# Modulation columns of the second model summed at the norms, the fourth layer's modulation products moved into a mixer

### What is the reference?

```python
mod = (c_act @ ada_w[l] + ada_b[l])[:, None, :]
sh1, sc1, g1, sh2, sc2, g2 = jnp.split(mod, 6, axis=-1)
h = _rmsnorm(x, norm_mix_w[l]) * (1 + sc1) + sh1
x = x + g1 * _mixer(h, ...)
h = _rmsnorm(x, norm_ffn_w[l]) * (1 + sc2) + sh2
x = x + g2 * _conv_ffn(h, ...)
```

### What was edited?

In the second model the columns of the modulation are summed in other pieces: for the third layer, columns 0 to 15 before the final norm of the first model, 16 to 31 between that norm's sum and the next, and 32 to 47 after the next. For the fourth layer, 0 to 15 stay ahead of the norm sum, 16 to 31 come after it, and 32 to 47 stay in attention, two at a step. The fourth layer's 24 pieces leave the third layer's FFN and go into the third layer's mixer: two after each of the nine steps of attention, and the last six one after each of the first mLSTM steps. In the first model, VectorE reads the gate columns 40 to 47 of the first layer before it makes the low parts of `h` and no longer after. In the MoE the end of the third layer's pieces is signalled before the last additions.

```diff
-MOD_PARTS = ((0, 2 * KB), (2 * KB, 5 * KB), (5 * KB, MODS))
+MOD_ENDS = (2 * KB, 4 * KB, 5 * KB, MODS)
...
TensorE:
-                fill(5)
                 for step in range(9):
                     if step < 8:
                         scores(step)
-
-                        modulation(5, MOD_PARTS[1][0] + 3 * step, MOD_PARTS[1][0] + 3 * step + 3)
+                        if li:
+                            if step == 0:
+                                fill(5)
+                            modulation(5, 4 * KB + 2 * step, 4 * KB + 2 * step + 2)
                         beside_attention(step)
...
             moe()
-            norm_sum()
             start_modulation()
             norm_sum()
+            fill(7)
+            modulation(7, 2 * KB, 4 * KB)
+            norm_sum()
+            modulation(7, 4 * KB, MODS)
             mixer2(0)
             norm_sum()
-            gate_modulation()
             ffn("u", 0, F0["conv0"])
             start_modulation()
             norm_sum()
+            fill(7)
+            modulation(7, 2 * KB, 4 * KB)
             mixer2(1)
             norm_sum()
-            gate_modulation()
             ffn("u", 1, F0["conv1"])
...
VectorE:
             def mixer2(li):
...
+                modulation(2 + li, 2 * KB, 4 * KB if li else MODS, 7)
+                pieces = iter(range(3 * ADA_PER_LAYER, 4 * ADA_PER_LAYER) if li == 0 else ())
+
+                def ada_next(count):
+                    for n in itertools.islice(pieces, count):
+                        ada_piece(n)
...
                 for step in range(9):
                     if 1 <= step:
                         normalised(step - 1)
                     if step < 8:
                         masked(step)
                     if step >= 2:
                         attended(step - 2)
-
-                modulation(2 + li, 1, 5)
+                    ada_next(2)
+                if li:
+                    modulation(3, 4 * KB, MODS, 5)
...
                     if step >= 3 and step % 2 == 1:
                         outputs((step - 3) // 2)
+                    ada_next(1)
+                if li == 0:
+                    ada_finish(3)
...
+                ada_finish(2)
                 add(EXPERTS - 1, range(4))
-                ada_finish(2)
...
             def conv_ffn(...)
                 for f in range(FFN_FB):
                     taps(f)
-                    for n in range(ADA_AT[f] if ada_layer is not None else 0):
-                        ada_piece(next(pieces))
...
             norm(scale_a[:, 1, :], h, "norm_mul")
+            modulation(0, 5 * KB, MODS, 7)
             split_h(1)
-            modulation(0, 2, 7)
             ffn(0, 1)
...
             split_h(5)
-            modulation(2, 2, 7)
-            conv_ffn(0, F0["conv0"], 3)
+            conv_ffn(0, F0["conv0"])
```

More of the change, by code:

```diff
@@ L17 @@
+import itertools
 from collections import Counter
@@ L570, in norm_sum, with modulation @@
                        inc="norm_sum" if kb == KB - 1 else None)
-            def modulation(b, j0=MOD_PARTS[0][0], j1=MOD_PARTS[0][1]):
+            def modulation(b, j0, j1):
                 for j in range(j0, j1):
@@ L576, in modulation @@
                     mm(bank[b][:, j:j + 1], ada_acc[:, piece, c:c + P], ones[:, 0:1],
-                       inc="mod_psum" if j + 1 in [end for _, end in MOD_PARTS] else None)
+                       inc="mod_psum" if j + 1 in MOD_ENDS else None)
             def start_modulation():
@@ L581, in start_modulation @@
                 fill(0)
-                modulation(0)
+                modulation(0, 0, 2 * KB)
             def gate_modulation():
                 fill(7)
-                modulation(7, *MOD_PARTS[2])
+                modulation(7, 5 * KB, MODS)
             def start():
@@ L699, in mixer1 @@
                 fill(2)
-                modulation(2, MOD_PARTS[1][0], MOD_PARTS[1][0] + KB)
+                modulation(2, 2 * KB, 3 * KB)
                 need("headsq_sb", 2)
@@ L704, in mixer1 @@
                     mm(bank[half][:, :], ones, M1["osq"][:, half * 512:(half + 1) * 512], inc="headsum_psum")
-                modulation(2, MOD_PARTS[1][0] + KB, MODS if li else MOD_PARTS[1][1])
+                modulation(2, 3 * KB, MODS if li else 5 * KB)
                 project_out("wout", li, (2, 3, 5, 4))
@@ L1829, in late, with modulation @@
                     ada_piece(next(late_pieces[li]))
-            def modulation(layer, part, b, parts=1):
-                need("mod_psum", parts)
+            def modulation(layer, c0, c1, b):
+                need("mod_psum", sum(c0 < end <= c1 for end in MOD_ENDS))
                 pack = (PACK1, PACK2)[layer // 2]
                 v = vcol[:, layer, :]
[L1836 to L1841, removed]
+                ins = tt(mod[:, c0:c1], bank[b][:, c0:c1], v[:, c0:c1], ALU.add)
+                tell(ins, None, b)
+                for part, name in enumerate(("norm_mix", "norm_ffn")):
+                    scales = slice((3 * part + 1) * KB, (3 * part + 2) * KB)
+                    if c0 <= scales.start and scales.stop <= c1:
+                        settle(stt(scale_a[:, part, :], mod[:, scales], 1.0, v[:, pack[name]:pack[name] + KB],
+                                   ALU.add, ALU.mult))
             def split_low(kind, li, chunk):
@@ L1873, in norm @@
                 if first:
-                    modulation(0, 0, 0)
+                    modulation(0, 0, 2 * KB, 0)
                 for kb in range(KB):
@@ L2034, in mixer1 @@
                 tell(ins, "ycat_ready")
-                modulation(li, 1, 2, parts=1 + li)
+                modulation(li, 2 * KB, MODS if li else 5 * KB, 2)
                 if li == 0:
@@ L2420, in moe_dense, with conv_ffn @@
                     ins.then_inc(s["x_ready"], 1)
-            def conv_ffn(li, f0, ada_layer):
+            def conv_ffn(li, f0):
                 t1, t2 = vcol[:, 4 + 2 * li, :], vcol[:, 5 + 2 * li, :]
                 c0 = f0 - F0["conv0"]
-                pieces = iter(range(0) if ada_layer is None else
-                              range(ada_layer * ADA_PER_LAYER, (ada_layer + 1) * ADA_PER_LAYER))
                 def taps(f):
@@ L2454, in conv_ffn @@
                         split_low("u", li, f // 2 + 1)
-                if ada_layer is not None:
-                    ada_finish(ada_layer)
                 dve.wait_ge(s["down_done"], f0 + FFN_FB)
@@ L2464, in _ @@
             norm(scale_a[:, 1, :], h, "norm_mul")
+            modulation(0, 5 * KB, MODS, 7)
             split_h(1)
-            modulation(0, 2, 7)
             ffn(0, 1)
-            modulation(1, 0, 0)
+            modulation(1, 0, 2 * KB, 0)
             norm(scale_a[:, 0, :], h, "norm_mul")
@@ L2474, in _ @@
             norm(vcol[:, 1, PACK1["final"]:PACK1["final"] + KB], x, "x_ready")
-            modulation(2, 0, 0)
+            modulation(2, 0, 2 * KB, 0)
             norm(scale_a[:, 0, :], h, "norm_mul")
@@ L2479, in _ @@
             split_h(5)
-            modulation(2, 2, 7)
-            conv_ffn(0, F0["conv0"], 3)
-            modulation(3, 0, 0)
+            conv_ffn(0, F0["conv0"])
+            modulation(3, 0, 2 * KB, 0)
             norm(scale_a[:, 0, :], h, "norm_mul")
@@ L2486, in _ @@
             split_h(7)
-            modulation(3, 2, 7)
-            conv_ffn(1, F0["conv1"], None)
+            conv_ffn(1, F0["conv1"])
             norm(vcol[:, 3, PACK2["final"]:PACK2["final"] + KB], x, "x_ready")
```

### What did one profiled run look like?

The page is one execution under the profiler, slowest core; times in us unless marked ns, Lnnn a source line. Parts: engine busy times, 40 slices in busy tenths (PEclk is TensorE's granted clock), DMA queues, the critical chain, the costliest instruction groups (busy, mean ns, idle before and its releaser), DMA issues.

```text
span 2468.2 us, 31172 instructions
## 1 busy us (share of the span) xinstructions
PE 2320.6 (94%) x12979; PEld 2016.1 (82%) x12979; DVE 1626.3 (66%) x1735; ACT 1112.6 (45%) x1210; POOL 55.4 (2%) x101
## 2 busy tenths in 40 slices
PE   3988999998999999999999899998999899998997
PEld 2768998787888888888888778777899778788997
DVE  5584876366898999989989632254888431364675
ACT  1322443315767767677777523121445232123553
POOL 1000000000000000000000000000000000000000
PEclk9979999987999999999999999999999999999999
DMA  9744987444999999999999744224788453233551
GB/s 326 287 174 146 329 310 241 136 171 179 379 353 372 369 352 378 359 363 372 352 378 363 252 105 136 86 71 134 260 275 288 117 139 103 69 118 104 188 174 65
DMA packets 338883, 578.38 MB, mean 234 GB/s; under 512 B 48082, under 2 KB 208810, under 8 KB 326450
## 3 DMA queue, kind: packets, MB, share of 16 engines
q1 hardware_dynamic: 324041, 474.36, 56.5%
q0 software_dynamic: 13824, 100.67, 10.5%
q10 hardware_dynamic: 873, 1.31, 0.2%
HBM read 575.26 MB, written 1.05 MB: 233 GB/s over the span
## 4 chain that ended last, share of the span: by engine, by line
PE 84%; DVE 9%; ACT 3%; issue 1%; SPq 1%; DMA 1%; DVEq 0%; ACTq 0%
PE bank L520 83%; DVE w_low L1796 2%; ACT arena L1358 2%; DVE ada_acc L1804 1%; DVE arena L1804 1%; SPq L409 1%; PE bank L1142 1%; ACT w_hi L1358 1%; DVE arena L1872 1%; DVE arena L2190 1%; DVE arena L2027 1%; ACT L1358 1%; DVE h L1804 0%; DMA gate_w<-in_rg_wx 0%; DVE arena L1796 0%
## 5 line engine op out<-in xcount | busy, mean ns | idle before, releaser
L1796 DVE TENSOR_TENSOR w_low<-ring,moe_w_hi 128x2048 fp32r<-128x2048 f32 x264 | 595.2, 2285 | 17.0 <-ACT moe_w_hi L1358 16.5
L1358 ACT ACTIVATE moe_w_hi<-ring 128x2048 fp32r<-128x2048 f32 x264 | 505.4, 1918 | 155.2 <-DMA ring<-in_moe_w 85.7
L520 PE MATMUL bank<-h,ring 128*128 128x256 f32 (+2 forms) x2208 | 512.1, 393 | 26.6 <-ACT h L1358 12.4
L520 PEld LDWEIGHTS bank<-h,ring 128*128 128x128 f32 (+2 forms) x2208 | 422.5, 193 | 104.7 <-issue 17.3
L520 PE MATMUL bank<-h_hi,w_hi 128*128 128x256 f32 x1056 | 265.6, 289 | 28.1 <-DVEq L1793 22.6
L520 PE MATMUL bank<-moe_w_hi,hx_hi 128*128 128x512 f32 (+1 forms) x768 | 285.3, 378 | 2.0 <-DVE hx_low L1796 2.0
L520 PE MATMUL bank<-moe_w_hi,hx_low 128*128 128x512 f32 (+1 forms) x768 | 284.1, 376 | 0.0
L520 PE MATMUL bank<-h_hi,w_low 128*128 128x256 f32 x1056 | 263.9, 286 | 0.0
L1358 ACT ACTIVATE arena<-bank 128x512 f32<-128x512 f32 (+2 forms) x174 | 91.8, 527 | 343.3 <-PE bank L520 322.1
L520 PEld LDWEIGHTS bank<-h_hi,w_hi 128*128 128x128 f32 x1056 | 204.0, 193 | 30.3 <-issue 22.7
L520 PEld LDWEIGHTS bank<-h_hi,w_low 128*128 128x128 f32 x1056 | 205.3, 194 | 0.0
(11 more groups left out here) (176 smaller groups left out, 3352.9 us busy)
## 6 DMA issues: line engine op xcount, KB each, us to landing
ring<-in_moe_w SPq DMA_DIRECT2D x264, 1024.0 KB, 6.0
ada_in<-in_ada_w POOLq DMA_DIRECT2D x96, 1024.0 KB, 7.5
ring<-in_w_in SPq DMA_DIRECT2D x56, 1024.0 KB, 5.4
ring<-in_ffn_w_up SPq DMA_DIRECT2D x44, 1024.0 KB, 6.4
ring<-in_ffn_w SPq DMA_DIRECT2D x33, 1024.0 KB, 5.7
ring<-in_ffn_w_down SPq DMA_DIRECT2D x22, 1024.0 KB, 5.1
ring<-in_w_out SPq DMA_DIRECT2D x16, 1024.0 KB, 5.1
ring<-in_w_br_mla SPq DMA_DIRECT2D x4, 1024.0 KB, 5.0
```

The source lines that it names most:

```text
L520: ins = nc.tensor.matmul(out, lhsT, rhs, start=start, stop=stop, skip_group_check=shared)
L1358: return nc.scalar.activation(out, in_, f, **kw)
L1796: return nc.vector.tensor_tensor(out, a, b, op)
```

### How fast was the old version?

| | |
|---|---|
| time, median of 3 runs | 2470.06 us (2469.25 to 2479.11) |
| the profiled execution: time, span | 2470.1 us, 2468.2 us |
| busy over the span | PE 94%, DVE 66%, ACT 45%, POOL 2% |
| chain that ended last, by engine | PE 84%, DVE 9%, ACT 3% |
| third layer, attention, 1532 to 1595 us | PE 61.44 us, DVE 13.61 us, DMA share 0.28 |
| third layer, mLSTM steps, 1595 to 1655 us | PE 59.90 us, DVE 24.71 us, DMA share 0.22 |
| third layer, FFN, 1725 to 1950 us | PE 209.53 us, DVE 179.08 us, DMA share 0.72 |
| fourth layer, FFN, 2250 to 2455 us | PE 197.85 us, DVE 129.66 us, DMA share 0.43 |

### Faster or slower?

The kernel now needs 1.1% less time.

The changed kernel takes 2444.53 us (median of 4 runs, 2442.97 to 2445.93), against 2469.65 us before: a ratio of 0.9889, 95% interval 0.9865 to 0.9914. The profiled execution has a span of 2442.5 us (before 2468.2), PE busy 95%, DVE 67%, ACT 46%; the chain that ended last is now 89% PE and 5% DVE.

What follows compares the result with a forecast made beforehand. Two stretches of the second model were taken to bound the change: the first convolutional FFN, waiting on VectorE's chain, and attention, with TensorE nearly always busy. Terms -18.2 - 7.2 - 0.5 + 5.8 + 3.6 + 0.6 = -15.9 us gave 2454 us, range 2445 to 2464.

Steps and rivals of the forecast that it cites:

- Gate columns off the FFN norms: At the FFN norms: taking the gate columns away saves 0.5 us.
- Without pieces the convolutional FFN costs what its twin, the fourth layer's FFN, does, plus the columns behind it: Third layer's FFN: without pieces 204.6 us like its twin, not 224.6, plus about 1.8 us for columns: -18.2 us.
- Pieces in the mixer: Third layer's mixer: 24 pieces mostly hidden, except +4.4 us at the last attention step and about 1.4 us just before.
- Columns out of attention: Attention: 24 columns leave layer three and 8 net layer four, at 0.227 us each: -7.2 us.
- Columns ahead of the norm sum after the MoE: After the MoE: 16 columns ahead of the norm sum add 3.6 us.
- 0.3 us of overrun: Behind the norm sums: the columns there overrun their wait by 0.3 us, twice, +0.6 us in the sum.
- The rival, eight attention steps each held by two pieces: Attention: each of eight steps waits for its two pieces, 37.6 us instead of 5.8, 2486 us; chance of slower 0.06.

### Why was the prediction right about the direction and wrong about the size?

The time fell by 25.1 us, 2469.65 to 2444.53, where 15.9 us were forecast. The main cause of the measured gain, and of the miss, is the entry of the three FFNs whose operands are split into high and low parts (the first layer's and the two convolutional ones). TensorE waits there for all eight PSUM banks, the memory that its products go to, before its first product. In the kernel before, bank 7 held the gate columns, which VectorE read only after it had made the eight low parts of `h`. The change takes the gate columns away from two of these entries and moves their read ahead of the low parts at the third; the entries, from the norm's reciprocal to the first product, fall from 3 x 8.70 us to 5.53, 2.96 and 2.96 us. That is 14.65 us by the traces, over half of the span's 25.7 us. With nothing but TensorE's wait for banks 4 to 7 put off to the first down product, the kernel before took 2453.8 us against 2470.9: 17.1 us, for 3 x 5.74 = 17.2 us of entry removed. This is shown, not argued.

1. *Gate columns off the FFN norms, -0.5 us: the step that failed.* The forecast gave no working for this term; it is about what the gate read and the gap behind it take at one norm on the chain that ended last, 0.09 and 0.35 us. Measured were 14.65 us at the three entries. What the read released was left out, and what it stood behind: the eight low parts, 3.25 us, lie ahead of the read in VectorE's order, and TensorE needs none of them for its first 32 products. The trace of before already said so: the first product was released by VectorE's queue after 7.52 us of idle time, and not by `h_hi`, the operand that it reads. The first model's FFN, where the change only swaps the read and the low parts, was given nothing in the forecast; its entry fell from 8.70 to 5.53 us. With only that swap at all three FFNs the kernel took 2464.1 us, 6.8 us less.

2. *Without pieces the convolutional FFN costs what its twin, the fourth layer's FFN, does, plus the columns behind it, -18.2 us: right.* Measured -17.8 us, 225.1 to 207.3. Of these, 10.7 us are idle time of TensorE (15.6 to 4.8 us) and 7.1 us busy time, at a granted clock of 0.98 in place of 0.96. The forecast had named the wait alone, but the twin inside the same trace, with 0.98 as well, carried both. With the change's other parts kept, the pieces put back alone made the FFN 16.1 us longer.

3. *Pieces in the mixer, +5.8 us: the waits right, a term missing.* The end of attention waits 4.85 us longer and the two steps before it about 1.0 us, against 4.4 and 1.4 forecast. (Three of the 24 pieces take 1.28 us and not 2.35; they stand ahead of these steps.) But from attention on, the mixer takes 9.7 and 10.1 us longer with pieces than without, in two pairs of traces that differ in the pieces' place alone. The clock makes 3.7 and 4.1 us of this: the 266 matmuls of the mLSTM steps, which follow, take 59.8 and 60.2 us at a granted clock of 0.93 and 0.92, and 56.1 us at 1.00. In all three traces of kernels with pieces in the mixer, the clock was 0.50 for the first 8 us behind the 6.51 us wait and 1.00 soon after. That the wait lowers it is likely but not shown: without pieces the wait is 1.66 us, and behind it the clock held 1.00 in three traces and fell to 0.50 in two, that of the kernel before among them (0.94 over these steps). The FFN gives back 16.1 and 16.25 us, so the move of the pieces is worth 6 to 7 us net by these sums, and 7.4 us by the times of a pair on one chip, where single runs spread over more than that.

4. *Columns out of attention, -7.2 us: right as a step, blurred in sum.* A step of attention went from 10.98 us with three columns to 10.31 us without: 0.67 us for three, the forecast's 0.227 us each. All of attention in the third layer, without columns and without pieces, fell from 62.6 to 56.9 us, where 5.4 us were forecast. The whole mixer fell by more, from 289.5 to 278.9 us; the granted clock over it rose from 0.97 to 0.99. The fourth layer's mixer shows only 0.1 us of the forecast's 1.5.

5. *Columns ahead of the norm sum after the MoE, +3.6 us and 0.3 us of overrun: mis-sized.* The stretch from TensorE's restart after the MoE to the next mixer's first product grew by 9.35 us, 18.5 to 27.8. The term took 3.63 us for 16 columns from a row that came after a norm sum; after 4.81 us of idle time at the restart they ran at a granted clock of 0.50 (1.2 GHz) and took 6.96 us. The Trainium skill's page "TensorE: Matmul & The Clock Gate", in its Part 1, lists an idle or cold TensorE at an effective 1.2 GHz; the trace agrees with its 0.50. The two norm sums behind them took 6.51 and 6.38 us where they had taken 5.58 and 5.38, and the whole stretch ran at 0.62 where it had 0.78 before. With the norm sum put first again, 32 columns behind it still took 11.65 us at 0.59, and the stretch 26.7 us, within the 25.8 to 27.8 us of four traces with the columns first.

6. *The rival, eight attention steps each held by two pieces, 2486 us, did not come true:* up to the short steps at its end, attention ran without idle time on TensorE (41.6 us busy in a stretch of 41.6 us).

Two errors of opposite sign thus met: the entries gave 14.2 us more than forecast, and the rest 4.4 us less. Put side by side, the kernel before and the changed one, both with the wait for banks 4 to 7 put off, took 2453.8 and 2443.4 us: the rest of the change is worth 10.4 us, not 15.4 (11.5 us beside the kernel before on each of the two chips). That the time came within 0.5 us of the forecast's range is thus in part luck: the steps that the forecast had counted gave less than it said, and the entries, which it had all but left out, gave more.

### What carries over to other kernels?

Ask of every wait what releases it, and compare that with the operand that the waiting instruction reads: where the releaser is something else, such as a bank's last reader, what stands ahead of it in its queue is the price, and not its own length. Wait for a buffer where it is first written, not at the top of a stage. Work moved into a gap of TensorE behind idle time is to be priced from a row at the clock that it will find there, and a longer wait of TensorE together with the clock behind it.

### What did the runs show of the hardware that was not expected?

The matmuls of one column by 128, two instructions a column, took 3.63 us for 32 at the full granted clock and 6.96 us at 0.50, nearly twice, though each streams a single column. TensorE stood idle for 4.51 to 5.19 us at the restart after the MoE's branch in all eight traces, and the profile shows no wait there; no run here tells what it does in that time. And behind the 6.51 us wait at the end of attention TensorE, busy throughout, ran at a granted clock of 0.50 for 8 us more. In two pairs of traces the steps that follow took 3.7 and 4.1 us longer than behind a wait of 1.66 us, nearly as much again as the 4.85 us by which the wait had grown.
